# Transposing by DMA instead of by TensorE in the MLP of a hybrid decoder block, with the last norm's product reordered

### What is the reference?

```python
# x: (8, 2048, 1024) float32, one layer; D_FF = 4096
h = rms_norm(x, norm_mix_pre)
...                                        # gMLP branch y_a, dilated attention branch y_b
merged = sigmoid(g_a + b0) * (y_a @ w_a_proj) + sigmoid(g_b + b1) * (y_b @ w_b_proj)
x = x + rms_norm(merged @ w_out, norm_mix_post)
h = rms_norm(x, norm_ffn_pre)
f = square(relu(h @ w_ff1)) @ w_ff2
x = x + rms_norm(f, norm_ffn_post)
```

### What was edited?

`front_tr` no longer makes eight TensorE transposes into a PSUM bank and one copy from there to `h2T`; it issues one transposing transfer from `xn3[ti]` to `h2T` on the SP queue. All four transfers of a window write the one name `h2T`, by which each waits for the one before it. For window 0 they are issued at the same places, but the third and the fourth together after the third product of `cgroup(6, 3)`; for the others all four stand after the first product of the window before. In `end_b` the product of the second half with the norm weights comes before the scale is known, and one operation then applies the scale and adds `x1`.

```diff
-    def front_tr(ti, pk, eng="act"):
-        pbf = ps[pk].bitcast(BF16)
-        for kc in range(8):
-            S.op("pe", lambda e, kc=kc: e.transpose(out=pbf[:, kc * 128:(kc + 1) * 128],
-                                                    in_=xn3[ti][:, kc * 128:(kc + 1) * 128], identity=ident[:]),
-                 reads=[f"xn3{ti}", "ident"], writes=[PK[pk]], signal=(kc == 7))
-        o, i = h2T[:, :, 128 * ti:128 * ti + 128], pbf.rearrange("p (k t) -> p k t", k=8)
-        if eng == "act":
-            S.op("act", lambda e: e.activation(out=o, in_=i, func=AF.Copy), reads=[], writes=[PK[pk], "h2T"])
-        else:
-            S.op("dve", lambda e: e.tensor_copy(out=o, in_=i), reads=[], writes=[PK[pk], "h2T"])
+    def front_tr(ti):
+        S.dma("sp", lambda e: e.dma_start_transpose(out=h2T[:, :, 128 * ti:128 * ti + 128], in_=xn3[ti][:]), f"h2t{ti}",
+              reads=[f"xn3{ti}"], writes=["h2T"])
...
         sqr(ps[pk], b, [], [PK[pk]])
         S.op("dve", lambda e: e.tensor_tensor(out=st3[:, a:a + 1], in0=st3[:, a:a + 1], in1=st3[:, b:b + 1], op=ALU.add),
              reads=[f"st3_{b}"], writes=[f"st3_{a}"])
+        S.op("dve", lambda e: e.tensor_tensor(out=hi, in0=ps[pk], in1=gb3[:, 2, 512:1024], op=ALU.mult),
+             reads=["gb32"], writes=[PK[pk], f"fsh{ti}"])
         rsq(st3[:, a:a + 1], EPS, [f"st3_{a}"])
         S.op("dve", lambda e: e.scalar_tensor_tensor(out=lo, in0=lo, scalar=st3[:, a:a + 1], in1=x1[:, 0:512], op0=ALU.mult, op1=ALU.add),
              reads=[f"st3_{a}", x1k], writes=[f"fsb{ti}"])
         store(12 + ti, ti, slice(0, 512))
-        S.op("dve", lambda e: e.scalar_tensor_tensor(out=hi, in0=ps[pk], scalar=st3[:, a:a + 1], in1=gb3[:, 2, 512:1024],
-                                                     op0=ALU.mult, op1=ALU.mult),
-             reads=[f"st3_{a}", "gb32"], writes=[PK[pk], f"fsh{ti}"])
-        S.op("dve", lambda e: e.tensor_tensor(out=hi, in0=hi, in1=x1[:, 512:1024], op=ALU.add), reads=[x1k], writes=[f"fsh{ti}"])
+        S.op("dve", lambda e: e.scalar_tensor_tensor(out=hi, in0=hi, scalar=st3[:, a:a + 1], in1=x1[:, 512:1024], op0=ALU.mult, op1=ALU.add),
+             reads=[f"st3_{a}", x1k], writes=[f"fsh{ti}"])
...
-    cgroup(6, 2, 0, False, [lambda: front_nrm(0, 1), lambda: front_tr(0, 6, "dve")])
+    cgroup(6, 2, 0, False, [lambda: front_nrm(0, 1), lambda: front_tr(0)])
     front_mm(0, 2, 2)
-    cgroup(7, 2, 0, False, [lambda: front_nrm(0, 2), lambda: front_tr(1, 7, "dve")])
+    cgroup(7, 2, 0, False, [lambda: front_nrm(0, 2), lambda: front_tr(1)])
...
-    cgroup(6, 3, 0, False, [lambda: front_nrm(0, 3), lambda: front_tr(2, 6, "dve")])
-    cgroup(7, 3, 0, False, [lambda: None, lambda: front_tr(3, 7, "dve")], bk=(4, 5, 1, 0))
+    cgroup(6, 3, 0, False, [lambda: front_nrm(0, 3), lambda: front_tr(2), lambda: front_tr(3)])
+    cgroup(7, 3, 0, False, bk=(4, 5, 1, 0))
...
         w1q.clear()
+        if w < 3:
+            for ti in range(4):
+                front_tr(ti)
...
-                    if w < 3 and hf == 0 and f8 in (3, 7) and q < 2:
-                        front_tr(2 * q + f8 // 4, A + 2 * q + f8 // 4)
```

### What does the profiler show before the change?

The page is one execution under the profiler, slowest core; times in us unless marked ns, Lnnn a source line. Parts: engine busy times, 40 slices in busy tenths (PEclk is TensorE's granted clock), DMA queues, the critical chain, the costliest instruction groups (busy, mean ns, idle before and its releaser), DMA issues.

```text
span 1193.0 us, 24233 instructions; the slowest of 8 cores (1186.9 to 1193.0 us)
## 1 busy us (share of the span) xinstructions
PE 1167.5 (98%) x8587; PEld 616.7 (52%) x8587; DVE 540.0 (45%) x926; ACT 541.8 (45%) x907; POOL 148.9 (12%) x207
## 2 busy tenths in 40 slices
PE   6899999999999999999999999999999999999997
PEld 3577766777664455444444444444444444444443
DVE  3656667766777777233233544201550055004303
ACT  4567788777886532211213654312542155205311
POOL 1000000000104476311100001010000000000100
PEclk9999999999999999999999999999999999999999
DMA  9575555652354794899931324434553446254731
GB/s 246 152 193 136 135 131 142 162 137 73 92 103 108 106 132 82 160 141 123 126 44 27 140 73 159 159 142 176 186 203 109 174 177 212 74 209 141 256 132 71
DMA packets 59766, 165.33 MB, mean 139 GB/s; under 512 B 22656, under 2 KB 27008, under 8 KB 50944
## 3 DMA queue, kind: packets, MB, share of 16 engines
q0 software_dynamic: 21504, 104.87, 37.7%
q1 hardware_dynamic: 38144, 58.91, 16.4%
HBM read 178.43 MB, written 31.46 MB: 176 GB/s over the span
## 4 chain that ended last, share of the span: by engine, by line
PE 89%; DVE 4%; ACT 3%; issue 2%; DMA 1%; SPq 0%; DVEq 0%; ACTq 0%
PE pss L260 35%; PE psc L260 29%; PE psa L260 24%; DMA sb_xt<-x 1%; DVE sb_bst L653 1%; ACT sb_sg L800 1%; ACT sb_junk L826 1%; ACT sb_sg L803 1%; DVE sb_xn L299 0%; DVE sb_x1a L849 0%; DVE sb_x1a L852 0%; SPq L269 0%; PE pss L308 0%; DVE sb_sg L809 0%; ACT sb_sg L805 0%
## 5 line engine op out<-in xcount | busy, mean ns | idle before, releaser
L529 ACT ACTIVATE sb_Et<-pss 128x1024 bf16<-128x1024 f32 x144 | 140.4, 1016 | 53.1 <-PE pss L260 44.5
L1008 DVE TENSOR_TENSOR sb_hT<-sb_hT 128x512 bf16<-128x512 bf16 x128 | 50.8, 421 | 232.1 <-ACT sb_hT L1006 232.1
L260 PE MATMUL psa<-sb_hT,sb_wqkv 128*128 128x512 bf16 x480 | 115.6, 384 | 4.8 <-DVE sb_xn L299 3.7
L550 DVE TENSOR_TENSOR sb_PT<-sb_Et,sb_EBh 128x512 bf16<-128x512 bf16 x208 | 86.9, 425 | 42.2 <-ACT sb_Et L529 29.4
L796 ACT ACTIVATE sb_sg<-pss,sb_bg 128x512 f32<-128x512 f32 x50 | 34.4, 687 | 137.2 <-PE pss L260 126.3
L260 PE MATMUL pss<-sb_hT,sb_wg 128*128 128x512 bf16 x416 | 94.5, 379 | 0.0
L260 PE MATMUL pss<-sb_w2b,sb_hT 128*128 128x512 bf16 x288 | 85.7, 379 | 0.0
L809 DVE SCALAR_TENSOR_TENSOR sb_sg<-sb_sg,psc 128x512 f32<-128x512 f32 x50 | 34.4, 688 | 109.8 <-PE psc L260 109.8
L260 PE MATMUL pss<-sb_h2T,sb_w1b 128*128 128x512 bf16 x352 | 79.6, 379 | 0.0
L260 PEld LDWEIGHTS psa<-sb_hT,sb_wqkv 128*128 128x128 bf16 x480 | 42.5, 98 | 55.9 <-issue 11.2
L260 PE MATMUL psc<-sb_PT,sb_vaug 128*128 128x128 bf16 (+1 forms) x752 | 67.7, 232 | 0.5 <-DVE sb_PT L550 0.3
(11 more groups left out here) (198 smaller groups left out, 1952.7 us busy)
## 6 DMA issues: line engine op xcount, KB each, us to landing
sb_w1b<-w_bf POOLq DMA_DIRECT2D x23, 1024.0 KB, 7.0
sb_mgw<-w_bf POOLq DMA_DIRECT2D x21, 1024.0 KB, 7.6
sb_w2b<-w_bf POOLq DMA_DIRECT2D x18, 1024.0 KB, 7.1
w_bf<-w POOLq DMA_DIRECT2D x16, 1024.0 KB, 14.9
sb_xt<-x SPq DMA_DIRECT2D x16, 512.0 KB, 11.8
sb_denbc<-sb_lden SPq DMA_DIRECT2D x64, 128.0 KB, 2.8
sb_xo<-x SPq DMA_DIRECT2D x16, 512.0 KB, 5.3
sb_wqkv<-w_qkv POOLq DMA_DIRECT2D x24, 256.0 KB, 5.4
```

The lines of the kernel that those rows point to most:

```text
L260: S.op("pe", lambda e: e.matmul(out, lhsT=lhsT, rhs=rhs, start=start, stop=stop, skip_group_check=True), reads=reads, writes=writes, signa ...
L529: S.op("act", lambda en: en.activation(out=e[:], in_=pS[:], func=AF.Exp), reads=[], writes=sk + [ek])
L550: S.op("dve", lambda en, h=h, eb2=eb2: en.tensor_tensor(out=v3(pt)[:, h, :].rearrange("p (a q) -> p a q", q=256), in0=v3(e)[:, h, :].rearr ...
L1008: S.op("dve", lambda e, fb=fb: e.tensor_tensor(out=hid[:, fb, :], in0=hid[:, fb, :], in1=hid[:, fb, :], op=ALU.mult), reads=[], writes=[f" ...
```

### How fast was the old version?

| | |
|---|---|
| Time, median of 3 runs | 1194.35 us (1194.19 to 1195.81) |
| Profiled execution, its own time | 1194.78 us |
| Its span, slowest core (core 6) | 1193.0 us |
| Spans of the 8 cores | 1186.9 to 1193.0 us |
| PE busy | 1167.5 us (98%) |
| DVE busy / ACT busy | 540.0 us (45%) / 541.8 us (45%) |
| DMA, mean over the span | 139 GB/s |
| Chain that ended last | PE 89%, DVE 4%, ACT 3%, issue 2%, DMA 1% |
| PE in the stretch 815 to 870 us, all in the MLP | 55.00 us busy, 256 matmuls |

### Faster or slower?

The edit saved 0.51% of the run time.

| | before | after |
|---|---|---|
| Time, median of 5 runs | 1195.53 us | 1189.24 us |
| Ratio to before, 95% interval | | 0.9949 [0.9933, 0.9965] |
| Profiled execution, its own time | 1194.78 us | 1189.35 us |
| Its spans, 8 cores | 1186.9 to 1193.0 us | 1183.0 to 1187.8 us |

The change makes the kernel 0.51% faster, about 6.1 us; the two medians lie 6.3 us apart.

The account below looks back on a forecast made before the run. TensorE was taken to bound the kernel wherever the change acts. From 1194.35 us, less 7.9 us (7.2 for tiles, 0.7 at the end), plus a 1.5 us wait, came 1188.0 us, range 1185.5 to 1198.0 us.

Parts of the forecast that it names:

- Sixteen tiles make 7.2 us, all on the path: Transposes of all windows: TensorE spends 0.45 us on a tile's eight transposes; removing sixteen tiles' worth saves 7.2 us.
- A wait of about 1.5 us in window 0 for the last transfer: Window 0, first product: transfer of 4 to 7 us against 4.5 us available, so TensorE waits about 1.5 us.
- Four in series fit into the 55 us of the second product: Windows 1 to 3: four transfers in series take 16 to 28 us within the second product's 55 us; nothing waits.
- the way to be slower that was feared most: Transfers of some 15 us: window 0 10.5 us late, TensorE held 5 us in three windows, 1212 us; slower overall 0.20.
- The end gives 0.7 us: Kernel's end: the 0.69 us addition leaves the path and the product fills the gap before the scale, saving 0.7 us.

### Why was the prediction right, and where it was wrong?

The main cause of the 6.1 us is that TensorE, busy in all of the MLP, no longer runs the transposes of windows 1 to 3: 12 tiles of 0.45 us, 5.4 us, and that nothing waits for the transfers that replace them. With all sixteen tiles moved, and the end as before, the kernel took 1189.44 us, a ratio of 0.9956; with window 0's four moved alone it took 1195.61 us, 1.0006. The two differ in those twelve tiles alone, and from the first block of the MLP's first product in window 0 to its last block in window 3 the cores need 430.3 us in the one and 435.7 us in the other, 5.4 us apart.

The forecast was 1188.0 us from 1194.35 us, a gain of 6.35 us, and 6.1 us were measured; the 1189.24 us lie higher because the five runs of before, with a median of 1195.53 us, lie higher than the three that the forecast began with.

- "Sixteen tiles make 7.2 us, all on the path": right for twelve, wrong for four. The four of window 0 do bring TensorE to the MLP 4 x 0.45 = 1.8 us earlier (its period for a tile falls from 10.80 to 10.36 us), but there the chain through ACT and DVE takes 10.65 us for a tile, as before, and TensorE already waited 0.4 us for it. TensorE runs ahead of it and waits 2.15 us for a PSUM bank (a part of the memory that TensorE writes) that the last gate group holds. That is 1.75 us more, so the 1.8 us are gone, and the run with window 0 alone shows just that.
- "A wait of about 1.5 us in window 0 for the last transfer": with the four tiles above this is the step that failed. The transfer was put at 4 to 7 us against some 4.5 us that were there, and the bank was not thought of. The transfer lands in 3.0 to 3.2 us; issued at 690.18 it is there about 1 us before the first product at 694.43, and no core waits for it. That 1.5 us lie near the 1.75 us of the real new wait is luck, and so the total came out well. With every transfer made twice TensorE did wait 2.0 us for them, the wait for the bank vanished, and the time was 1188.91 us, as with the change itself. With two blocks in banks 6 and 7 instead, the wait was gone and the time 1186.09 us. So the bank is the cause, not the transfer.
- "Four in series fit into the 55 us of the second product": right. They took 10.6 us to issue, and none landed later than 8.1 us after its issue. With each made twice, eight took 30.4 to 39.7 us; one transfer then took 20.6 us and TensorE waited 0.5 us for it on one core of eight, and the time was no longer than with the change itself. So the way to be slower that was feared most, transfers of some 15 us that hold TensorE in each window, did not come about; with twice the transfers the slack begins to end.
- "The end gives 0.7 us": right in mechanism and nearly in size. The product fits the gap before the scale; on the last tile 0.73 us fewer lie between the sum of squares and the last store, and the cores' last stretches are 0.6 us shorter than before. In the time it can't be resolved.
- The sum, with the terms as measured: 5.4 + 1.8 - 1.75 + 0.6 = 6.05 us, where the ratio says 6.1 us. Its interval goes from 4.2 to 8.0 us, so the time doesn't confirm the sum to a tenth; the terms rest on the stretches within the cores. The sum leaves out the loss of some cores that follows.

Some cores lose a little more. In after, two of eight cores need 1.6 us longer than the others for the MLP up to that last block. Windows of time on core 7, with the granted clock in the third column from the right:

```profile
694.40:698.00 3.60, 3.60 (x17) 1.47 (x15) 0.55 (x1) 2.68 (x5) 0.00 (x0) 1.00 0.68 263
700.20:703.60 3.40, 3.40 (x10) 1.31 (x11) 1.81 (x4) 0.24 (x1) 0.00 (x0) 0.58 0.00 0
703.60:706.00 2.40, 2.40 (x12) 0.98 (x11) 0.42 (x1) 0.76 (x2) 0.00 (x0) 0.88 0.00 0
```

Ahead of the wait the granted clock is 1.00 (2.4 GHz); behind it, it is 0.50 (1.2 GHz) in each us from 701 to 704, and sixteen matmuls take 5.14 us (700.20 to 705.34) instead of 3.45. In the three kernels with the wait of 2.1 to 2.2 us (the change, its transposes without its new end, and window 0 alone), 3 of 24 cores show this (granted clock 0.91 over 690 to 710 us, 1.00 on the others). In after, core 7 is the slowest core, so its 1.6 us stand in the profiled span. With the blocks in free banks, and so without the wait, no core shows it.

### What carries over to other kernels?

Taking work off the engine that bounds a stretch pays in full only where the next chain is clearly shorter: compare the two periods, tile by tile, before counting the saving. Here it paid 0.45 us a tile in the MLP and nothing in the gate merge, where the chain through ACT and DVE was only 0.15 us a tile shorter than TensorE and already ended in a wait of 0.4 us. A wait that appears right after such a stretch can be for a buffer that the slower chain still holds; here other banks for two blocks removed it.

### What did the hardware show that was not expected?

- A transposing transfer of 128x1024 bf16 between on-chip buffers landed in 3.0 to 3.1 us (least and median on each core), SP was taken for 1.22 or 1.23 us by each, and next to the weight loads of 1 MB the slowest took 6.1 to 8.1 us by core, and up to 20.6 us with twice as many. The Trainium skill, "VectorE: DVE Perf Modes", section on the three transpose paths, gives 1309 ns by DMA and 390 ns by TensorE for one 128x128 tile; here eight tiles came to 0.39 us each by transfer and, in a row, to 0.056 us each on TensorE, so the measurement is what to plan with.
- Behind a wait of 2.1 to 2.2 us TensorE's granted clock stood at its lower level, 1.2 GHz, on 3 of 24 cores, at 1.6 to 1.7 us each, and stayed at 2.4 GHz on the other 21; behind waits of 2.0 us, in the run with doubled transfers, it stayed there on all seven cores. With a wait of 3.05 us in that run, core 7's next sixteen matmuls took 4.79 us instead of 3.45, at a granted clock of 0.64 from 693.6 to 697.5 us. The Trainium skill, "TensorE: Matmul & The Clock Gate", Part 1, has an idle TensorE fall to 1.2 GHz; these four cores agree with it, and what sets them apart from those that kept their clock no run here shows.
